# A chunk's three matmul passes over both halves together, consecutive matmuls alternating between two PSUM banks

**Profile.** The page is one execution under the profiler, slowest core; times in us unless marked ns, Lnnn a source line. Parts: engine busy times, 40 slices in busy tenths (PEclk is TensorE's granted clock), DMA queues, the critical chain, the costliest instruction groups (busy, mean ns, idle before and its releaser), DMA issues.

```text
span 2251.8 us, 43103 instructions
## 1 busy us (share of the span) xinstructions
PE 2225.5 (99%) x18446; PEld 2165.0 (96%) x18446; DVE 1549.1 (69%) x2611; ACT 1081.9 (48%) x1625; POOL 414.6 (18%) x327
## 2 busy tenths in 40 slices
PE   8999999999999999999999999999999999999998
PEld 7999999999999999999999988999999999999998
DVE  5556566664565567659999988899846457777564
ACT  4445554644544455344333666554545444444443
POOL 5110000000000000078878300570001001010000
PEclk9999999999999999999999999999999999999999
DMA  7766444655566665555655556566555545545652
GB/s 223 189 111 190 148 137 151 204 165 183 182 187 187 187 188 170 169 160 169 187 159 184 177 174 176 157 191 191 176 172 171 170 139 169 157 149 169 206 187 95
DMA packets 378793, 385.88 MB, mean 171 GB/s; under 512 B 14086, under 2 KB 371862, under 8 KB 378408
## 3 DMA queue, kind: packets, MB, share of 16 engines
q1 hardware_dynamic: 374394, 378.54, 55.0%
q0 software_dynamic: 2464, 3.21, 1.5%
q10 hardware_dynamic: 1744, 1.38, 0.2%
HBM read 380.72 MB, written 4.12 MB: 171 GB/s over the span
## 4 chain that ended last, share of the span: by engine, by line
PE 94%; DVE 3%; DMA 1%; ACT 1%; issue 1%; SPq 0%; POOL 0%; ACTq 0%; DVEq 0%
PE ps L449 29%; PE ps L457 28%; PE ps L453 28%; PE ps L2551 1%; DMA raw<-in_w_in_dram 1%; PE ps L2371 1%; PE ps L2600 1%; DVE wlo L401 1%; PE ps L2388 1%; PE ps L2620 1%; PE ps L2580 0%; PE ps L2407 0%; DVE op_lo L533 0%; ACT whi L394 0%; DVE ps L1797 0%
## 5 line engine op out<-in xcount | busy, mean ns | idle before, releaser
L394 ACT ACTIVATE whi<-raw 128x1024 fp32r<-128x1024 f32 (+1 forms) x688 | 722.6, 1055 | 875.6 <-PE ps L457 839.9
L401 DVE TENSOR_TENSOR wlo<-raw,whi 128x1024 fp32r<-128x1024 f32 x554 | 668.5, 1223 | 443.4 <-ACT whi L394 442.5
L449 PE MATMUL ps<-op_hi,whi 128*128 128x256 f32 (+1 forms) x5440 | 791.5, 288 | 4.5 <-DVE op_lo L1357 2.6
L453 PE MATMUL ps<-op_lo,whi 128*128 128x256 f32 (+1 forms) x5440 | 772.2, 284 | 1.1 <-DVE op_lo L1664 0.6
L457 PE MATMUL ps<-op_hi,wlo 128*128 128x256 f32 (+1 forms) x5440 | 771.2, 284 | 0.3 <-POOL wlo L401 0.3
L449 PEld LDWEIGHTS ps<-op_hi,whi 128*128 128x128 f32 x5440 | 704.2, 188 | 22.3 <-issue 12.9
L453 PEld LDWEIGHTS ps<-op_lo,whi 128*128 128x128 f32 x5440 | 706.0, 188 | 1.8 <-DVE op_lo L1664 0.8
L457 PEld LDWEIGHTS ps<-op_hi,wlo 128*128 128x128 f32 x5440 | 705.6, 188 | 0.6 <-POOL wlo L401 0.5
L401 POOL TENSOR_TENSOR wlo<-raw,whi 128x1024 fp32r<-128x1024 f32 x134 | 332.0, 2489 | 1065.0 <-ACT whi L394 1064.8
L1797 DVE SCALAR_TENSOR_TENSOR ps<-arena,param_cols,ps 128x257 f32<-128x257 f32 (+6 forms) x448 | 183.3, 488 | 0.4
L1488 DVE SCALAR_TENSOR_TENSOR arena<-arena,nslopes,ps 128x128 f32<-128x128 f32 (+1 forms) x64 | 23.7, 411 | 49.7 <-PE ps L2371 48.8
(11 more groups left out here) (383 smaller groups left out, 1437.6 us busy)
## 6 DMA issues: line engine op xcount, KB each, us to landing
raw<-in_e_w_in_dram SPq DMA_DIRECT2D x96, 1024.0 KB, 5.4
raw<-in_w_in_dram SPq DMA_DIRECT2D x84, 1024.0 KB, 5.3
raw<-in_o_w_in_dram SPq DMA_DIRECT2D x64, 1024.0 KB, 5.9
raw<-in_e_w_out_dram SPq DMA_DIRECT2D x32, 1024.0 KB, 5.7
raw<-in_w_out_dram SPq DMA_DIRECT2D x16, 1024.0 KB, 5.7
raw<-in_w_ple_gate_dram SPq DMA_DIRECT2D x16, 1024.0 KB, 5.7
raw<-in_o_w_out_dram SPq DMA_DIRECT2D x16, 1024.0 KB, 5.7
arena<-cum_rows SPq DMA_DIRECT2D x16, 544.0 KB, 6.4
```

Source lines behind the costliest of these rows:

```text
L394: nc.scalar.activation(half_view(whi[c % 2], c, n), half_view(raw[c % RING], c, n), ACT.Copy).then_inc(hi_ready, 1)
L401: own.tensor_tensor(half_view(wlo[c % 2], c, n), half_view(raw[c % RING], c, n), half_view(whi[c % 2], c, n).bitcast(F), ALU.subtract).the ...
L449: nc.tensor.matmul(o, hi8[c % 2][:, k, n * P:(n + 1) * P], MH[:, t, off:off + NT], start=(i % cpp == 0 and k == 0), stop=False)
L453: nc.tensor.matmul(o, hi8[c % 2][:, k, n * P:(n + 1) * P], ML[:, t, off:off + NT], start=False, stop=False)
```

**Old kernel.**

- time, median of 3 runs: 2254.0 us (2253.47 to 2254.01)
- span of the profiled execution: 2251.8 us, 43103 instructions
- TensorE matmul (PE) busy: 2225.5 us, 99% of the span, 18446 instructions
- TensorE weight load (PEld) busy: 2165.0 us, 96%
- VectorE (DVE) / ScalarE (ACT) / GpSimd (POOL) busy: 1549.1 / 1081.9 / 414.6 us
- matmul busy by line, 5440 each: L449, L453, L457: 791.5, 772.2, 771.2 us
- idle time of PE just before L449, L453, L457: 4.5, 1.1, 0.3 us
- chain that ended last, by engine: PE 94%, DVE 3%, DMA 1%, ACT 1%
- DMA: 385.88 MB, mean 171 GB/s

**Computes.**

```python
def reference(x, p, norm_g, w_in, ...):
    x = first_block(...)      # h = rms_norm(x); proj = h @ w_in; attention, spatial gating
                              # merged = g_a * (o_a @ w_up_a) + g_b * (o_b @ w_up_b)
                              # x = x + merged @ w_out
                              # x = x + sigmoid(x @ w_ple_gate) * (p @ w_ple)
    return second_block(x, ...)

def even_layer(h, ...):
    proj = rmsnorm(h, norm_g) @ w_in        # 2048 x 12352
    ...                                     # state-space mixer and convolution branch
    return h + concatenate([y_a, y_b]) @ w_out

def odd_layer(h, ...):
    proj = rmsnorm(h, norm_g) @ w_in        # 2048 x 8192
    ...                                     # neighbourhood attention
    return h + o @ w_out
```

**Modification.**

`stream_pe` no longer calls `multiply` for one half and then for the other. It waits for the high parts of both halves, then runs three passes over the chunk: sixteen matmuls of high weights by MH, sixteen of high weights by ML, then, after the low parts of both halves, sixteen of low weights by MH. Within a pass the two halves take turns, so that consecutive matmuls go to banks b and b + 1 with the same activation tile. `half_done` is raised by the last matmul of each half, which are now the last two of the chunk. The number of matmuls, their shapes and their weight loads are the same. The streams that call `multiply` themselves (the attention, scan and neighbourhood parts) are as before.

```diff
--- before.py
+++ after.py
@@ -459,10 +459,42 @@
             mm.then_inc(half_done, 1)
 
         def stream_pe(pe, name, NT=S1, off=0, tile0=0, need=None, lo=0, hi=None):
+
             s = ST[name]
+            cpp = s.chunks // s.pairs
             for i in range(lo, s.chunks if hi is None else hi):
+                c, j = s.c0 + i, i // cpp
+                b = 2 * ((s.p0 + j) % 2)
+                first, last = i % cpp == 0, i % cpp == cpp - 1
+                if first and s.p0 + j >= 2:
+                    pe.wait_ge(acc_free, s.p0 + j - 1)
+                tiles_ = [tile0 + 8 * (i % cpp) + k for k in range(8)]
+
+                def group_wait(sem, t):
+                    if need is not None and j == 0:
+                        g0, groups = SPL[need]
+                        per = 8 * cpp // groups
+                        if (t - tile0) % per == 0:
+                            pe.wait_ge(sem, g0 + (t - tile0) // per + 1)
+
+                pe.wait_ge(hi_ready, 2 * c + 2)
+                for k, t in enumerate(tiles_):
+                    group_wait(ml_ready if need == "h1" else mh_ready, t)
+                    for n in range(2):
+                        nc.tensor.matmul(ps[:, b + n, 0:NT], hi8[c % 2][:, k, n * P:(n + 1) * P], MH[:, t, off:off + NT],
+                                         start=(first and k == 0), stop=False)
+                for k, t in enumerate(tiles_):
+                    group_wait(ml_ready, t)
+                    for n in range(2):
+                        nc.tensor.matmul(ps[:, b + n, 0:NT], hi8[c % 2][:, k, n * P:(n + 1) * P], ML[:, t, off:off + NT], start=False, stop=False)
                 for n in range(2):
-                    multiply(pe, s, i, n, NT, off, tile0, need)
+                    lo_wait(pe, c, n)
+                for k, t in enumerate(tiles_):
+                    for n in range(2):
+                        mm = nc.tensor.matmul(ps[:, b + n, 0:NT], lo8[c % 2][:, k, n * P:(n + 1) * P], MH[:, t, off:off + NT],
+                                              start=False, stop=(last and k == 7))
+                        if k == 7:
+                            mm.then_inc(half_done, 1)
 
         def narrow(pe, name, n, NT):
 
```

**Estimate beforehand.** The prediction took TensorE to bound the kernel, its matmul side busy for 99% of the span. Terms of 0 + 1 - 1 + 0.4 us gave 2254.4 us; it predicted 2254.5 us, range 2250.5 to 2260.

**After the run.** New time over old: 1.0075, so slower.

The changed kernel took 2271.1 us (median of 4 runs, 2269.8 to 2271.6) against 2254.0 us: a ratio of 1.0075, with a 95% interval of 1.0063 to 1.0087. That is 17 us slower.

The account below looks back on a forecast made before the run.

Parts of the forecast that it names:

- strongest case for slower: ScalarE's split late at one in four of 50-odd chunk pairs, up to 1.5 us each: 8 us lost, 2262 us; slower: 0.20.
- the rate term of zero: In the big products, matmuls and weight loads keep their number and no matmul gets shorter or longer: 0 us.
- The bank: From L457 to the next L449 the bank changes, yet the step stays 0.94 us: no fixed cost to remove.
- The time goes with the columns: Matmuls of 256 columns take 117.5 ns, of 272 columns 125 ns: both put at 0.459 ns a column.
- The wait term: Across the convolution streams, both high halves needed at chunk start, the second's margin falling from 3.7 to 0.7 us: 1 us of new waits.
- the tail: At the very end, one half's addition, formerly overlapped, comes behind the computing as one VectorE operation: 0.42 us.
- the 1 us that sixteen matmuls a pass were to hide at the operand splits: At the ends of the operand splits, sixteen matmuls a pass instead of eight hide about 1 us of waits.

**Why the prediction was wrong.**

The prediction was 2254.5 us, within 2250.5 to 2260; the kernel took 2271.1 us. Its strongest case for slower, 2262 us, was that ScalarE would come late with splitting the weights (rounding a half of a chunk to its high part). That cause did act, but it was given 8 us: TensorE's waits for these splits rose from 1.0 to 4.7 us. (How the 8 us come about is not said; one boundary in four of 50, at the 1.5 us named as the most, would be up to 19.) The larger cause was missed.

The main cause: the change moved the order in which TensorE reads the activation tiles, from 0 1 2 3 to 0 0 1 1, and in that order each matmul takes longer, 119.2 ns in place of 117.5 or 118.3 (256 columns) and 125.8 in place of 125.0 or 125.8 (272). Over 11443 steps between matmuls that is 11.1 of the 18.1 us between the two profiled spans. With one half of the weights and one bank for eight matmuls on end, the weights in the order 0 4 1 5 2 6 3 7 and the tiles in line, a matmul of 256 columns took 117.62 ns; with the tiles in that order too and nothing else changed, 119.06 ns. Reading the tiles in line again, while weight halves and banks still alternate after every matmul, brought the rate back (+0.5 us in all against the kernel before) and the time to 2262.9 us. Changing only the bank after every matmul, or only the order of the weights, left the rate where it was (117.6 ns). The other 6.7 us are gaps between matmuls.

The step that failed is the rate term of zero. The prediction had it that a matmul takes 0.459 ns a column at both widths (for 272 columns it is 0.460), that the change of bank between two groups of eight costs nothing, and that therefore nothing in the rate could change.

- The bank: right, and shown. Banks changing after every matmul, with tiles in line, ran at 117.62 ns against 117.63. The Trainium skill, in "TensorE: Matmul & The Clock Gate", section "A second HAM failure mode: psum-queue depth-cycling", tells of a kernel in which cycling through PSUM banks made TensorE idle between groups and its clock drop and rise. Nothing of the kind is seen here: between 600 and 800 us the granted clock is 1.00 in both kernels (the 2.4 GHz level), TensorE is busy for all 200 us, and each matmul is still 1.7 ns longer.
- The rest of "nothing can change": wrong. The rows that it read compared a bank change with no bank change, but every group in them reads tiles 0 to 7 in line. They could not show what another order costs, and the prediction did not ask what else the new loop moves.
- "The time goes with the columns": a coincidence of the two stretches looked at. The kernel before has 118.3 ns in its merge stream and 125.8 in others, so two widths at one rate each did not settle the law. A look at a third stretch would have shown that a matmul has more than one rate.

What in the tile order costs is narrowed down and not settled. The first guess, that a tile read twice in a row costs, fell: tiles 0 0 2 2 4 4 6 6, with the odd ones left out, ran at 116.7 ns, faster than in line. The guess that any break in the line costs fell with it. What fits all eleven kernels that were measured (before, changed and nine variants) is whether the tile number is even or odd. Even only: 116.7 ns. Even and odd in turn: 117.5 or 118.3. Two even, two odd (0 0 1 1 and 0 4 1 5 alike): 119.2. A tile is 272 floats, 1088 bytes, 17 times 64, so modulo 128 bytes the odd tiles begin 64 bytes off the even ones. That the start address matters in this way is argued from the orders alone. The two slow orders also agree in the tile number modulo 4, so a longer period than 128 bytes would fit as well, and tiles padded to a longer row were not tried.

The wait term, 1 us, was too small as well. The gaps cost 6.7 us, 3.5 of them in the stream with the sigmoid, where the prediction had looked. It took the first two of the four splits that ScalarE starts at 1042.05 us for both halves of a chunk that begins at 1044.80, and found 0.7 us of margin. But 1044.80 is the second half of the chunk that begins at 1041.80. In that stream the sigmoid stands between the splits of half 0 and half 1. The first of the four splits is this half 1: in the old order it is needed at 1044.80, 1.7 us after it is done at 1043.1; in the new order, at 1041.80, it is 1.3 us late. In the changed kernel TensorE waits for ScalarE three times there, 2.7 us by the table of waits, the longest 1.7 us. The mechanism was right and the half was misread; the code, where the sigmoid call stands between the two splits, would have told.

Two small terms: the tail was given 0.4 us and cost about 0.1, with both additions done in 0.75 us; the 1 us that sixteen matmuls a pass were to hide at the operand splits shrank to some tenths, as TensorE's waits for operand splits are 4.1 us in the changed kernel and 4.5 before.

With the three passes and both deadlines kept, but half 0's eight matmuls ahead of half 1's in each pass, the kernel took 2256.7 us: 3.0 us of gaps, 2.9 of them in the sigmoid stream, as small gains and losses elsewhere cancel. With halves alternating and tiles in line it was 2262.9 us and 7.1 us of gaps. The 4.1 us between the two lie in five places of 0.8 to 0.9 us each (between 800 and 985, 985 and 1070, 1500 and 1600, 1700 and 1800, and 1800 and 1900 us). They differ, among other things, in that half 0 is done, and may be split anew, eight matmuls earlier in the first; that this is the whole of the difference was not shown.

**What to carry to other kernels.**

A reordered loop changes the sequence of every operand, not just of the one that the reorder is about: write down for each operand the old and the new sequence of addresses before calling the rate unchanged. A step of 1 to 2 ns in 118 is invisible in any wait table and still cost 11 us here; it is read from the starts of groups of equal matmuls, in several stretches. Where one engine prepares two halves with other work between them, a deadline that moves from "each half" to "both halves" has to be checked for the half behind that work.

**What the runs showed of the hardware.**

With the same instructions, shapes and granted clock, a float32r matmul of 256 columns ran at 116.7, 117.5, 118.3 or 119.2 ns, steady through a whole stretch, and one of 272 columns at 125.0 or 125.8. Which one depended on the order of the tiles of the moving operand; the order of the weight loads (117.62 ns in jumps, 117.63 in line) and the alternation of PSUM banks (117.62) did not move it. With the tiles in line the rate is 117.5 or 118.3 ns: it differs between streams of one kernel, in one run it changed within a stream with the loop the same (5.68 and then 5.64 us for 48 matmuls), and why was not found.
